# Second x chunk on one queue, two weight slabs held back, and a new order of gate blocks, in a mixer layer on eight cores

### Which function is being tuned?

```python
h = rmsnorm(x, pre_w)                    # x: 4096 x 1024 for each core, f32
P = h @ w_in                             # 1024 x 2816: xc, bg, cg, gc | xp, gp | q, ga
y_c = bg * short_conv_causal(cg * xc, conv_w)                  # width 3
y_p = groupwise_linear(mean_w(xp) - xp, pool_w) * pool_scale   # w = 2, 4, 8, 16
y_a = memory_attention(q, rmsnorm(mem, mem_w), w_kv)           # 4 heads, 256 memory rows
y = concat(y_c * silu(gc), y_p * silu(gp), y_a * silu(ga)) @ w_out
out = x + rmsnorm(y, post_w)
```

### Which lines change?

All four tiles of the second x chunk are issued by SP, in front of the small pool parameters; ACT issues none. POOL starts the weights when the first x tile has landed, and it issues kb 6 and 7 of the first slab, and all that follows on its queue, only when the first tile of the second chunk has landed. In the stage list the ga blocks of chunk 1 go ahead of foldT, gc0 and gc1 of chunk 0 to the two sides of fold, and gc2 of chunk 0 and gc0 of chunk 1 ahead of mT. ACT's order of gates follows.

```diff
     order += blocks("gp", 3, 1) + blocks("q", 2, 1)
-    order += [("foldT",), ("in", "ga0", 1), ("fold",), ("in", "ga1", 1)] + blocks("xp", 3, 0)
-    order += blocks("gc", 3, 0) + [("mT",), ("in", "gc0", 1), ("k",), ("in", "xp0", 1), ("v",)]
-    order += [("in", "gc1", 1), ("in", "xp1", 1), ("in", "gc2", 1), ("in", "xp2", 1)]
+    order += blocks("ga", 2, 1) + [("foldT",), ("in", "gc0", 0), ("fold",), ("in", "gc1", 0)] + blocks("xp", 3, 0)
+    order += [("in", "gc2", 0), ("in", "gc0", 1), ("mT",), ("in", "gc1", 1), ("k",), ("in", "xp0", 1), ("v",)]
+    order += [("in", "xp1", 1), ("in", "gc2", 1), ("in", "xp2", 1)]
...
-            for i in range(2, 4):
-                e.wait_ge(s_hb, i + 1)
-                e.dma_start(out=xin[i][:], in_=x_d[(4 + i) * 128:(5 + i) * 128, :]).then_inc(s_x[i], 16)
...
-            gate("ga0", 1)
+            gate("gc0", 0)
...
-            gate("ga1", 1)
+            gate("gc1", 0)
...
-            for j in range(3):
-                gate("gc%d" % j, 0)
+            gate("gc2", 0)
+            gate("gc0", 1)
...
-            gate("gc0", 1)
+            gate("gc1", 1)
...
-            e.wait_ge(s_ident, 2)
+            e.wait_ge(s_x[0], 16)
             for n, (a, z) in enumerate(SLABS):
...
                 for kb in range(KB):
+                    if n == 0 and kb == 6:
+                        e.wait_ge(s_x[0], 32)
                     e.dma_start(out=w_in_sb[:, kb, a:z], in_=win_v[:, kb, a:z]).then_inc(s_win[n][kb], 16)
...
             load_x(0)
             e.wait_ge(s_x[3], 16)
-            load_x(1, 2)
+            load_x(1)
```

More of the change, by code:

```diff
@@ L644, in _ @@
                     query(c, p)
-                if c == 0:
-                    gate("ga0", 0)
-                    gate("ga1", 0)
+                gate("ga0", c)
+                gate("ga1", c)
             for g in range(1, 4, 2):
@@ L677, in _ @@
                 e.activation(out=v_sb[:, mb, :], in_=ps[:, b, 0:256], func=AF.Copy).then_inc(s_read[b])
-            gate("gc1", 1)
             pool_in(1, 1)
@@ L1061, in filled, with load_x @@
                 e.wait_ge(s_fill[b], full)
-            def load_x(c, n=4):
-                for i in range(n):
+            def load_x(c):
+                for i in range(4):
                     if c > 0:
```

### What does the profiler show before the change?

How to read it: one execution, slowest core, us unless ns; L and a number is a source line. 1 busy time by engine, 2 the same in 40 slices (tenths; PEclk the granted TensorE clock), 3 DMA queues, 4 the chain that set the end, 5 groups by cost and what they waited for, 6 DMA issues and landing times.

```text
span 493.4 us, 8159 instructions; the slowest of 8 cores (487.9 to 493.4 us)
## 1 busy us (share of the span) xinstructions
PE 468.8 (95%) x2319; PEld 211.0 (43%) x2319; DVE 334.3 (68%) x501; ACT 270.9 (55%) x529; POOL 34.7 (7%) x85
## 2 busy tenths in 40 slices
PE   2859999999999999999999999999999999999995
PEld 2425655334444344443444344443444344443442
DVE  3423288498978657972898658882898648762986
ACT  5164594685544756447644756447644653447344
POOL 6800000010001000000001000000001000000000
PEclk9897999999999999999999999999999999999999
DMA  7999999508218911691129511691129111501124
GB/s 191 202 188 178 168 173 248 216 2 246 97 43 191 321 46 43 138 326 50 43 90 235 226 48 44 130 333 49 44 83 228 62 56 44 205 10 43 44 86 171
DMA packets 45133, 65.85 MB, mean 133 GB/s; under 512 B 27817, under 2 KB 31010, under 8 KB 45090
## 3 DMA queue, kind: packets, MB, share of 16 engines
q1 hardware_dynamic: 39392, 55.35, 36.3%
q0 software_dynamic: 5360, 8.91, 12.6%
q10 hardware_dynamic: 338, 1.06, 0.6%
HBM read 51.16 MB, written 16.78 MB: 138 GB/s over the span
## 4 chain that ended last, share of the span: by engine, by line
PE 85%; DMA 5%; DVE 3%; issue 2%; ACT 2%; DVEq 0%; SPq 0%; ACTq 0%
PE ps_all L352 56%; PE ps_all L453 21%; DMA xin<-x 5%; PE ps_all L418 2%; PE ps_all L430 2%; PE ps_all L436 1%; DVE ta L895 1%; DVE ta L889 1%; PE ps_all L462 1%; PE ps_all L315 1%; PE ps_all L336 1%; DVE tpost L918 1%; ACT junk L519 1%; ACT xr L668 0%; DVE hb L805 0%
## 5 line engine op out<-in xcount | busy, mean ns | idle before, releaser
L352 PE MATMUL ps_all<-xT,w_in_sb 128*128 128x512 bf16 x1352 | 302.7, 379 | 0.0
L352 PEld LDWEIGHTS ps_all<-xT,w_in_sb 128*128 128x128 bf16 x1352 | 129.2, 98 | 160.7 <-issue 14.7
L453 PE MATMUL ps_all<-w_out_sb,YT 128*128 128x512 bf16 x496 | 111.5, 379 | 1.0 <-DVE tpost L918 1.0
L918 DVE SCALAR_TENSOR_TENSOR tpost<-ps_all,rstd_y,postw_bc 128x1024 f32<-128x1024 f32 x28 | 35.9, 1282 | 70.1 <-ACT rstd_y L527 69.9
L453 PEld LDWEIGHTS ps_all<-w_out_sb,YT 128*128 128x128 bf16 x496 | 47.9, 98 | 59.9 <-issue 3.3
L519 ACT ACTIVATE junk<-ps_all 128x1024 bf16<-128x1024 f32 (+1 forms) x33 | 32.9, 998 | 69.2 <-PE ps_all L453 68.5
L519 ACT ACTIVATE junk<-xin 128x1024 bf16<-128x1024 f32 x32 | 33.7, 1054 | 18.1 <-DMA xin<-x 16.8
L859 DVE SCALAR_TENSOR_TENSOR sB<-sA,wcol 128x525 f32<-128x525 f32 (+1 forms) x48 | 36.5, 760 | 5.4 <-DVE sA L855 0.5
L923 DVE TENSOR_TENSOR xr<-tpost,xr 128x1024 f32<-128x1024 f32 x28 | 34.3, 1225 | 4.8 <-DVE tpost L918 4.8
L805 DVE TENSOR_SCALAR hb<-xin,rstd_in 128x1024 bf16<-128x1024 f32 x32 | 22.7, 759 | 21.4 <-ACT rstd_in L527 21.4
L514 ACT ACTIVATE E<-ps_all 128x512 bf16<-128x512 f32 x64 | 35.0, 608 | 0.0
(11 more groups left out here) (96 smaller groups left out, 377.8 us busy)
## 6 DMA issues: line engine op xcount, KB each, us to landing
xin<-x SPq DMA_DIRECT2D x30, 512.0 KB, 8.3
xr<-x SPq DMA_DIRECT2D x28, 512.0 KB, 11.1
out<-xr SPq DMA_DIRECT2D x28, 512.0 KB, 2.8
w_in_sb<-w_in POOLq DMA_DIRECT2D x8, 288.0 KB, 48.6
w_in_sb<-w_in POOLq DMA_DIRECT2D x8, 224.0 KB, 13.9
w_in_sb<-w_in POOLq DMA_DIRECT2D x8, 192.0 KB, 28.6
out<-xin SPq DMA_DIRECT2D x3, 512.0 KB, 2.7
w_out_sb<-w_out POOLq DMA_DIRECT2D x5, 256.0 KB, 66.3
```

Source lines behind the costliest of these rows:

```text
L352: ins = e.matmul(ps[:, b, :], lhsT=weights(name, kb), rhs=xT[c % 2][:, kb, :], start=(kb == 0), stop=(kb == KB - 1))
L453: ins = e.matmul(ps[:, b + half, :], lhsT=YT[c % 2][:, kb, i * 128:(i + 1) * 128], rhs=w_out_sb[:, kb, half * 512:(half + 1) * 512], start ...
L918: e.scalar_tensor_tensor(out=tpost[:].rearrange("p (a f) -> p a f", a=2), in0=ps[:, b:b + 2, :], scalar=rstd_y[:, i:i + 1], in1=postw_bc[: ...
```

### How long did it take before?

| quantity | value |
|---|---|
| time, median of 3 runs | 494.16 us (492.18 to 495.12) |
| the profiled execution | 494.97 us, its slowest core's span 493.4 us (core 7) |
| spans of the eight cores | 487.9 to 493.4 us |
| granted PE clock, mean over a core | 0.987 to 0.999 |
| PE busy, core 7 | 468.8 us (95%) |
| DVE, ACT, POOL busy | 334.3, 270.9, 34.7 us |
| matmuls of one projection block on one kb | 379 ns each, x1352 |
| chain that ended last | PE 85%, DMA 5%, DVE 3%, issue 2%, ACT 2% |

### What happened to the run time?

Faster: a run takes 0.62% less time than it did.

The changed kernel took 490.34 us, the median of 7 runs (489.89 to 492.83), beside 494.08 us for the kernel before (7 runs, 492.18 to 495.12). The ratio is 0.9938, with a 95% interval of 0.9921 to 0.9955: 3.7 us less. The profiled execution after took 490.34 us, and its slowest core is now core 1 with a span of 488.8 us, where before it was core 7 with 493.4 us.

What follows compares the result with a forecast made beforehand. PE carries the chain nearly everywhere, so the change pays only through PE's idle time at the start. Transposes -4.1, new order +0.8, clock -0.5 sum to -3.8 us: 490.4 us, between 487.3 and 495.0.

Steps and rivals of the forecast that it cites:

- stand idle for the scaled second chunk: Start, slowest core: PE stands still 5.10 us until chunk 1 is scaled, transposes start at 36.37; landing order counts.
- Four tiles on one queue: Second x chunk: tiles land in order, last near 28, `hb` whole near 31, transposes at 32.3, 4.1 us earlier.
- the allowance of some 5 us for latency and weights: Second chunk's loads: four tiles want 10 us from about 13, 14 to 16 with latency and weights beside them.
- "2.1 us each": Kernel before: three tiles went through ACT and DVE one after the other until 36.37, at 2.1 us each.
- The held slabs: First weight slab: held back, kb 6 and 7 may come some 2 us later; kb 6 was already 0.81 late.
- kb 7 goes behind the transposes: First weight slab: kb 7 was said to run after the transposes anyway, when its later arrival was considered.
- The new order: Memory transposes: xp blocks move two blocks later, mT only one, so PE waits there by about 0.8 us.
- The clock term: Start: the shorter PE pause may spare a little of the low clock, counted as 0.5 us gained.
- The forecast of the other side: Second chunk: one queue gets a smaller share, last tile near 36, `hb` at 39, 497.5 us; slower overall 0.12.

### Why was the prediction right?

The prediction was 490.4 us, and 490.34 was measured. The main cause is that PE can begin the transposes of the second chunk of x earlier: on the slowest core it began them at 31.90 us instead of 36.37, which is 4.5 us beside the 4.6 us by which that span became shorter. It takes two things for that, the scaled second chunk and the row blocks 6 and 7 of the first weight slab (kb 6 and 7), and the change has the first whole at 31.3 us instead of 36.2, at the price of 0.5 us on kb 6. Order of landing is the cause, and not the order of blocks: with that order put back and the loads left as changed, the kernel took 490.5 us; with the holds and the new order kept, but the second chunk on two queues again, it took 494.07 us, as much as before.

Point by point:

- PE was said to stand idle for the scaled second chunk, in a stretch where the DMA is full, so that the order of landing counts. This held. On core 7 the DMA share is 1.04 to 1.08 between 28 and 44 us before and 1.08 to 1.10 after, and the bytes moved in the whole execution are the same (65.85 MB).
- Four tiles on one queue were to land in order, the last near 28, with only the last tile's work behind it; the transposes were put at 32.3, 4.1 us earlier. The last tile was taken up at 28.58, between 27.5 and 30.0 on the eight cores, and the latest core started its transposes at 32.86, against 36.99 before: 4.1 us. The working behind it was rougher than its result. Two tiles in 4.9 us, the rate of the first chunk, was not far from what came (21.37 to 26.81 for two, at most), but the first tile took 9.5 us from the issue of its load (11.87 to 21.37), so that the allowance of some 5 us for latency and weights did much of the work. And "2.1 us each" for three tiles behind the late one was a mean with the last tile's scaling in it: in the kernel before, ACT took a tile every 1.77 us (30.00, 31.77, 33.53).
- The held slabs were to come some 2 us later. On the slowest core kb 6 ran at 30.09 instead of 29.60, 0.5 us later, but PE now waits 3.1 us for it where it waited 0.8 before, and `hb`, the scaled chunk, is whole at 31.3, 0.8 us ahead of the end of kb 6's matmuls. Weights and x now come nearly together. That kb 7 goes behind the transposes, and so is in no hurry, was wrong: PE's wait for kb 7 stands ahead of them, and it cost 0.7 and 1.0 us on two cores after the change.
- The new order was to cost 0.8 us at the memory transposes: PE waits 1.01 us there, on every core. From the first block of the second chunk to the first output projection seven cores took 71.1 to 71.2 us before, and all eight 72.3 after, 1.1 us more; with the old order put back, five cores were at 71.2 again. The slowest core before, with 70.64, was an exception, so that the two slowest cores differ by 1.66. So the cost was rightly seen, and it stands in the trace; the time of the slowest core doesn't show it (490.5 us with the old order, with the latest transposes at 33.35 instead of 32.86, in one execution of each).
- The clock term, 0.5 us, was too small. From the first transposes to the first block of the second chunk, the same work took 6.19 us before and 4.67 after, 1.5 us less. On core 7, compared with itself, it took 3.3 us, 2.9 less; two cores of eight took only 3.3 us before, six do after. Before, behind a pause of 5.1 us, the engine ran at a mean granted clock of 0.60 in 36 to 44 us (1.0 is 2.4 GHz; the lower level is 1.2 GHz). After, behind a pause of 3.1 us, the low stretch on core 7 lay in 28 to 36 us with 0.79, and 36 to 44 stood at 1.00. Between the two slowest cores the 1.0 us of gain that was missed here and the 0.9 us that was missed of the loss behind it (1.66 instead of 0.8) cancel, so that the closeness of the sum, within 0.1 us, is in part luck.

What the prediction did not tell is that the parts need one another. It gave the queue the gain and the holds a small price. Taken out of the full change one at a time, each load part cost most of the 3.7 us or all of it: with the two queues put back the kernel took 494.07 us, without the hold of kb 6 and 7 492.87, and with the weights started early as before 492.61. Put into the kernel before by itself, the one queue gave a ratio of 0.9981, and the hold of kb 6 and 7 0.9984, which is not told from no change; all three load parts together, with the old order of blocks, gave 0.9929. The hold of the weights' start was not tried by itself.

The traces of the slowest cores say what was waited for. With the queue alone the tiles came in order but late, and PE waited 5.8 us for `hb`. With both holds, the new order and two queues, PE waited 5.5 us for weights and another 1.1 right ahead of the transposes, and the third and fourth tile piled up behind the second. With everything but the start hold the second chunk was early (`hb` whole at 31.0 us), and yet PE waited 5.0 us for kb 6 and began the transposes at 34.19. So an early second chunk is not enough without the weights; why kb 6 came later in that kernel is open.

The Trainium skill, "DMA: Bandwidth & Descriptors", section "Queues, rings and completion order", states that a DMA engine goes round between the queues that have work for it, a packet at a time. In the kernel before, the third and fourth tile, on the other queue, needed no wait for a load behind the second (taken up at 30.00, 31.77 and 33.53), which agrees with it. It would by itself give two queues a larger share against the weights than one; no run here measured the shares.

The forecast of the other side, a last tile near 36 and 497.5 us because one queue is served less than two, did not come about on any core: the latest last tile was taken up at 30.0.

### What carries over to other kernels?

Where the DMA is full and an engine waits for one tile out of many, look for the order of landing before the number of bytes. On one queue the tiles came in order here, so that the work on each could run beside the next load; with two queues the work piled up behind the tile that came late. Look at the competing stream of weights as well, and test the parts together: here the one queue by itself gave 0.2% and with both holds 0.6%, and one hold without the other added nothing to it, since PE then waited for the other of the two things that it needed. When eight cores are timed by the slowest, look at the late cores: in the profiled executions the latest span before fell from 493.4 to 488.4 us on the same core (7), while the fast core 2 went from 487.9 to 488.3.

### What did the runs show of the hardware?

In the kernel before, one core of each neighbouring pair (0 and 1, 2 and 3, and so on) was late at the start: the matmuls of the first stage began at 16.00 and 18.63, 16.12 and 18.14, 17.51 and 15.86, 15.71 and 17.88. After the change the differences are 0.6 to 0.8 us instead of 1.7 to 2.6, as in 15.99 and 16.78. With the weights starting early and only the queue changed they were 1.3 to 2.1 us. But an early start of the weights doesn't make the difference by itself: with it put back into the changed kernel the pairs differed by 0.1 to 1.0 us. These are single executions, and with the hold of kb 6 and 7 alone (the weights starting early too) one pair still differed by 1.8 us, so what evens the cores out isn't settled.
